# Own-column weights among the last key tiles, and five slots for the rows added to the scores

### What does this kernel compute?

```python
h = rms_norm(x, attn_norm_g)                       # 512 x 2048
(q_n, kc, vc, ks, vs, kw, vw, g_n,
 q_f, k_f, v_f, f_l, m_a, m_b) = split(h @ w_in)
y_nsa = nsa_attention(...)    # 8 heads: compressed, selected and window branch, a bias per head on the scores
y_fox = fox_attention(...)    # 8 heads: a decay row per head on the scores
merged = sigmoid(m_a) * (y_nsa @ w_branch_nsa) + sigmoid(m_b) * (y_fox @ w_branch_fox)
x = x + merged @ w_out
u, v = split(rms_norm(x, ffn_norm_g) @ w_up)
x = x + (gelu(causal_dwconv(u)) * v) @ w_down
out = rms_norm(x, final_norm_g)
```

### What was edited?

Each half of the last eight key tiles is followed by one half of an own tile, so 16 of the 56 own halves move to among the keys and 40 stay behind them. The 4 attention steps of the key stage now span both kinds; the other 28 lie over the 40 halves that are left. The rows get five slots, each with its own semaphore; the two new slots lie in memory that the keys' inputs held. One extra ring slot for own halves is given up for them (`MORE1` 4 to 3), seven late loads instead of six are issued among the own halves, and the last late slots are taken in another order.

```diff
-HALVES += both([("key", i_) for i_ in range(8, N_KEY)] + [("own", j_) for j_ in range(EARLY_OWN, N_OWN)])
+WITH_KEYS = 16
+more_ = both(("own", j_) for j_ in range(EARLY_OWN, N_OWN))
+for n_, half_ in enumerate(both(("key", i_) for i_ in range(8, N_KEY))):
+    HALVES += [half_, more_[n_]]
+KEYS_END = len(HALVES)
+HALVES += more_[WITH_KEYS:]
...
-N_KEY_PIECES = sum(HALVES[n_][0] == "key" for n_, _ in PIECES)
+N_KEY_PIECES = sum(n_ < KEYS_END for n_, _ in PIECES)
...
-TAIL = LAST_HALF["key", N_KEY - 1] + 1
-IN_H = 6
-LATE_AT = {TAIL + 6 + 7 * i_: i_ for i_ in range(5)}
-LATE_AT[TAIL + 48] = 5
-MORE1, MORE_FROM = 4, TAIL + RING1
+TAIL = KEYS_END
+IN_H = 7
+LATE_AT = {TAIL + 4 + 6 * i_: i_ for i_ in range(5)}
+LATE_AT[TAIL + 36] = 5
+LATE_AT[TAIL + 39] = 6
+MORE1, MORE_FROM = 3, TAIL + RING1
...
-ROWS = 3
+ROWS, ROWS_FIXED = 5, 3
+def row_loaded(i):
+    return 16 * (i // ROWS + 1)
...
-                                                         40 * KB, 48 * KB, SPLIT_AT + 8 * KB * SPLIT1, P_AT])]
+                                                         40 * KB, SPLIT_AT + 8 * KB * SPLIT1, 48 * KB, P_AT])]
+    bias_h = at("bias_h", 52 * KB, [P, ROWS - ROWS_FIXED, SEQ])
...
+            if n == 11:
+                sp.wait_ge(logit_ok, N_STEPS)
...
-        pool.dma_start(bias[0:Q], bias_rows(0, ROWS)).then_inc(bias_in, 16)
-        for i in range(ROWS, 2 * HEADS):
-            pool.wait_ge(logit_ok, row_free(i - ROWS))
-            pool.wait_ge(bias_in, 16 * (i - ROWS + 1))
-            source = bias_rows(i, 1) if i < HEADS else bass.AP(after_dram, (i - HEADS) * SEQ, [[0, Q], [1, SEQ]])
-            row = bias[0:Q, i % ROWS:i % ROWS + 1, :] if i < HEADS else bias[0:Q, i % ROWS, :]
-            pool.dma_start(row, source).then_inc(bias_in, 16)
+        for i in range(2 * HEADS):
+            if i == ROWS_FIXED:
+                pool.wait_ge(kv_used, ORD[LAST_HALF["key", N_KEY - 1]] + 1)
+            if i >= ROWS:
+                pool.wait_ge(logit_ok, row_free(i - ROWS))
+            source = bias_row(i) if i < HEADS else bass.AP(after_dram, (i - HEADS) * SEQ, [[0, Q], [1, SEQ]])
+            pool.dma_start(row(i), source).then_inc(row_in[i % ROWS], 16)
```

More of the change, by code:

```diff
@@ L256, in build @@
     BIAS_AT = used[0]
-    bias = place("bias", [P, ROWS, SEQ])
+    bias = place("bias", [P, ROWS_FIXED, SEQ])
     q_t = place("q_t", [P, 2 * HEADS, Q])
@@ L344, in sem @@
         return ctx.enter_context(nc.semaphore(name))
-    xo_in, cols_in, fl_in, ident_in, tab_in, mask_in, w2_in, bias_in, r_out = (
-        sem(n) for n in ("xo_in", "cols_in", "fl_in", "ident_in", "tab_in", "mask_in", "w2_in", "bias_in", "r_out"))
+    xo_in, cols_in, fl_in, ident_in, tab_in, mask_in, w2_in, r_out = (
+        sem(n) for n in ("xo_in", "cols_in", "fl_in", "ident_in", "tab_in", "mask_in", "w2_in", "r_out"))
+    row_in = [sem(f"row_in{i}") for i in range(ROWS)]
     after_ps, after_ok, after_out, foxb_ok = sem("after_ps"), sem("after_ok"), sem("after_out"), sem("foxb_ok")
@@ L384, in build, with row @@
     block = ctx.enter_context(nc.Block())
+    def row(i):
+        slot = i % ROWS
+        return bias[0:Q, slot, :] if slot < ROWS_FIXED else bias_h[0:Q, slot - ROWS_FIXED, :]
     def ring1_slot(n):
@@ L428, in _ @@
             if n == MORE_FROM:
-                sp.wait_ge(kv_used, ORD[TAIL - 1] + 1)
+                sp.wait_ge(kv_used, ORD[LAST_HALF["key", N_KEY - 1]] + 1)
             if n in LATE_AT:
@@ L432, in _ @@
                     sp.wait_ge(score_done, N_NSA)
+                if LATE_AT[n] == 6:
+                    sp.wait_ge(pv_done, PV_NSA)
                 late_load(LATE_AT[n])
@@ L439, in _ @@
         for n in range(IN_H, len(LATE)):
-            if n == 6:
-                sp.wait_ge(pv_done, PV_NSA)
             if n == 7:
@@ L842, in split_high @@
             elif o >= SPLIT1:
-                act.wait_ge(kv_used, ORD[TAIL - 1] + 1)
+                act.wait_ge(kv_used, ORD[LAST_HALF["key", N_KEY - 1]] + 1)
             A(w_hi[b][:], ring1[slot][:], ACT.Copy).then_inc(kv_hi, 1)
@@ L1185, in _ @@
         dve.wait_ge(gates_ok, 1)
-        dve.wait_ge(bias_in, 16)
         def fox_bias(h):
@@ L1191, in fox_bias @@
             i = HEADS + h
-            dve.wait_ge(bias_in, 16 * (i - ROWS + 2))
-            V.tensor_tensor(bias[0:Q, i % ROWS, :], bias[0:Q, i % ROWS, :], mask[0:Q, :], ALU.add).then_inc(foxb_ok, 1)
+            dve.wait_ge(row_in[i % ROWS], row_loaded(i))
+            V.tensor_tensor(row(i), row(i), mask[0:Q, :], ALU.add).then_inc(foxb_ok, 1)
         def finish(a):
@@ L1225, in logits @@
                 w = N_CMP if b == CMP else SEQ
-                if b == CMP and h >= ROWS:
-                    dve.wait_ge(bias_in, 16 * (h - ROWS + 2))
-                row = bias[0:Q, (h if b != FOX else HEADS + h) % ROWS, :]
+                if b == CMP:
+                    dve.wait_ge(row_in[h % ROWS], row_loaded(h))
+                added = row(h if b != FOX else HEADS + h)
                 if b == FOX:
                     dve.wait_ge(foxb_ok, h + 1)
-                shift = row[:, CMP_BLOCK - 1::CMP_STRIDE] if b == CMP else row
+                shift = added[:, CMP_BLOCK - 1::CMP_STRIDE] if b == CMP else added
                 ins = V.tensor_tensor_reduce(out=p_sb[0:Q, a % 2, 0:w], in0=pb[SCORE_BANKS[a % 2]][0:Q, 0:w], in1=shift, scale=1.0,
@@ L1385, in _, with bias_row @@
         pool.wait_ge(r_out, 16)
-        def bias_rows(h0, n):
-            return bass.AP(r_dram, h0 * R_LEN, [[1, Q], [R_LEN, n], [1, SEQ]])
+        def bias_row(h):
+            return bass.AP(r_dram, h * R_LEN, [[1, Q], [1, SEQ]])
         pool.wait_ge(after_ok, 1)
```

### Where does the old version spend its time?

How to read it: one execution, slowest core, us unless ns; L and a number is a source line. 1 busy time by engine, 2 the same in 40 slices (tenths; PEclk the granted TensorE clock), 3 DMA queues, 4 the chain that set the end, 5 groups by cost and what they waited for, 6 DMA issues and landing times.

```text
span 1118.3 us, 12194 instructions; the slowest of 8 cores (1085.7 to 1118.3 us)
## 1 busy us (share of the span) xinstructions
PE 1032.3 (92%) x4572; PEld 684.3 (61%) x4572; DVE 713.0 (64%) x971; ACT 605.5 (54%) x763; POOL 15.4 (1%) x32
## 2 busy tenths in 40 slices
PE   4889998999999999989987999899999998999895
PEld 3666777777777788645555565555555554555453
DVE  2561222343333333477877998799989888878886
ACT  3731322343333322366665887787777676667674
POOL 1100000000000000000000000000000000000000
PEclk9977877999999999989998999899999999999998
DMA  8830645444555332599994899999999999999992
GB/s 266 239 130 21 159 140 171 138 147 167 169 160 174 124 99 81 132 323 311 296 293 175 291 327 329 338 340 333 336 338 334 335 343 336 331 341 335 333 356 93
DMA packets 50453, 270.77 MB, mean 242 GB/s; under 512 B 6263, under 2 KB 6519, under 8 KB 28185
## 3 DMA queue, kind: packets, MB, share of 16 engines
q1 hardware_dynamic: 46976, 256.40, 69.5%
q10 hardware_dynamic: 1805, 9.68, 2.8%
q0 software_dynamic: 1616, 3.94, 1.5%
HBM read 269.43 MB, written 0.56 MB: 241 GB/s over the span
## 4 chain that ended last, share of the span: by engine, by line
PE 57%; DMA 30%; DVE 7%; ACT 3%; issue 2%; SPq 0%; ACTq 0%; DVEq 0%; POOLq 0%
DMA ring<-in_w_up_v 18%; PE bank L467 14%; PE bank L468 13%; PE bank L469 13%; DMA ring<-in_w_own 5%; PE bank L536 4%; PE bank L538 4%; PE bank L537 4%; DVE w_lo L1248 3%; DMA bias<-after_dram 3%; DMA x<-in_x_all 3%; PE bank L499 2%; DVE w_lo L1085 1%; DMA ring<-in_w_key 1%; ACT w_hi L953 1%
## 5 line engine op out<-in xcount | busy, mean ns | idle before, releaser
L1248 DVE TENSOR_TENSOR w_lo<-ring,w_hi 128x1024 fp32r<-128x1024 f32 x328 | 384.9, 1220 | 58.1 <-ACT w_hi L953 56.3
L953 ACT ACTIVATE w_hi<-ring 128x1024 fp32r<-128x1024 f32 x328 | 332.8, 1052 | 71.7 <-PE bank L469 31.7
L1085 DVE TENSOR_TENSOR w_lo<-ring,w_hi 128x1024 fp32r<-128x1024 f32 x152 | 185.0, 1221 | 233.6 <-ACT w_hi L844 232.9
L844 ACT ACTIVATE w_hi<-ring 128x1024 fp32r<-128x1024 f32 x152 | 158.2, 1055 | 264.8 <-PE bank L469 94.8
L467 PE MATMUL bank<-w_hi,ho_hi 128*66 128x512 f32 (+1 forms) x608 | 251.6, 414 | 22.7 <-DVE w_lo L1085 17.4
L468 PE MATMUL bank<-w_lo,ho_hi 128*66 128x512 f32 (+1 forms) x608 | 242.5, 399 | 0.0
L469 PE MATMUL bank<-w_hi,ho_lo 128*66 128x512 f32 (+1 forms) x608 | 242.3, 399 | 0.0
L467 PEld LDWEIGHTS bank<-w_hi,ho_hi 128*66 128x66 f32 (+1 forms) x608 | 84.2, 139 | 91.0 <-DVE w_lo L1085 25.5
L467 PE MATMUL bank<-h_hi,w_hi 128*128 128x512 f32 x256 | 108.3, 423 | 29.1 <-DVE h_lo L1080 15.3
L469 PEld LDWEIGHTS bank<-w_hi,ho_lo 128*66 128x66 f32 (+1 forms) x608 | 83.8, 138 | 59.3 <-issue 2.1
L468 PEld LDWEIGHTS bank<-w_lo,ho_hi 128*66 128x66 f32 (+1 forms) x608 | 84.3, 139 | 54.3 <-issue 5.6
(11 more groups left out here) (200 smaller groups left out, 813.1 us busy)
## 6 DMA issues: line engine op xcount, KB each, us to landing
ring<-in_w_own SPq DMA_DIRECT2D x96, 512.0 KB, 6.7
ring<-in_w_up_u SPq DMA_DIRECT2D x44, 1024.0 KB, 30.9
ring<-in_w_up_v SPq DMA_DIRECT2D x44, 1024.0 KB, 32.5
ring<-in_w_down SPq DMA_DIRECT2D x44, 1024.0 KB, 32.8
ring<-in_w_key SPq DMA_DIRECT2D x32, 512.0 KB, 4.9
ring<-in_w_out SPq DMA_DIRECT2D x16, 1024.0 KB, 18.7
ring<-in_w_val SPq DMA_DIRECT2D x24, 512.0 KB, 4.5
ring<-in_w_bra SPq DMA_DIRECT2D x8, 1024.0 KB, 13.4
```

Of the source, the lines that this page charges most:

```text
L844: A(w_hi[b][:], ring1[slot][:], ACT.Copy).then_inc(kv_hi, 1)
L953: A(w_hi[b][:], ring2[slot][:, HALF * (n % 2):HALF * (n % 2) + HALF], ACT.Copy).then_inc(late_hi, 1)
L1085: V.tensor_tensor(w_lo[b][:], ring1[ring1_slot(n)[0]][:], w_hi[b][:].bitcast(F32), ALU.subtract).then_inc(kv_lo, 1)
L1248: V.tensor_tensor(w_lo[b][:], ring2[slot][:, HALF * (n % 2):HALF * (n % 2) + HALF], w_hi[b][:].bitcast(F32), ALU.subtract).then_inc(late_l ...
```

### How fast was the old version?

| what | value |
|---|---|
| median of 3 runs | 1111.24 us |
| the profiled execution's own time | 1120.31 us |
| its span on the slowest core (core 2) | 1118.3 us |
| spans of the eight cores | 1085.7 to 1118.3 us |
| TensorE matmul busy | 1032.3 us (92%) |
| VectorE busy | 713.0 us (64%) |
| ScalarE busy | 605.5 us (54%) |
| bytes moved, mean rate | 270.77 MB, 242 GB/s |
| loads of own columns | 96 of 512.0 KB, median 6.7 us to landing |
| chain that ended last, by engine | PE 57%, DMA 30%, DVE 7%, ACT 3%, issue 2% |
| of that, rows loaded from `after_dram` | 3% |

### What was expected?

The prediction took the remainder behind the keys as transfer-bound: 25 us of transfers moved for 21 us of TensorE work nets 4 us, plus 10 us of idle transfer time, sum 14 us, giving 1097 us, range 1083 to 1109 us.

### Faster or slower?

The kernel now needs 0.57% less time.

| kernel | median | runs | ratio to before, 95% interval |
|---|---|---|---|
| before | 1111.6 us | 14 | 1 |
| changed | 1103.59 us | 14 | 0.9943 [0.9916, 0.9970] |

The change makes the kernel 0.57% faster, about 6.3 us of 1111.6, where 14 us had been forecast. The ratio compares undisturbed runs alone, so it isn't the quotient of the two medians. The profiled execution took 1114.51 us; its slowest core is core 6, with a span of 1112.5 us.

The account below looks back on a forecast made before the run.

Parts of the forecast that it names:

- 4 us net for the new order: Remainder behind the keys, taken as transfer-bound: 25 us of transfers moved under the keys minus 21 us of added TensorE work.
- 10 us of the transfers' idle time at the handover to the late weights: Between 580 and 620 us: somewhat over half of 18 us idle transfer time comes back through five slots and earlier weights.
- waits for split weights: Stage of the own columns: TensorE waits 17.4 us in all for split weights, which arrive late behind their loads.
- TensorE's added work in the key stage: Key stage: 16 own halves, six matmuls of 0.22 us each per half, make it 21 us longer.
- The transfers moved under the keys: Key stage: 16 x 512 KB, 8.4 MB or 25 us at 333 GB/s, move into time when the queue was idle.
- The second reckoning of the forecast: Listed stretches of the own stage: TensorE's own idle time there, 13 us, gives the same size as the 14 us sum.
- the reload costs 8.06 us each time: Just ahead of the 580 us gap: the chain runs through reloading a row added to the scores, 8.06 us each time.
- the two terms add up: Whole change: 4 us net from moved transfers and 10 us of idle transfer time sum to 14 us gained.
- The way named for a slower kernel: Own stage: softmax chain sets the step, 1.43 halves each instead of 2; about 1130 us; slower by over 1%: 0.06.

### Why the forecast had the right sign and was too large

The forecast was a sum of two terms: 4 us net for the new order (25 us of transfers moved into idle time, for 21 us more of TensorE work in the key stage), and 10 us of the transfers' idle time at the handover to the late weights, which the five slots would give back. The measured gain is 6.3 us (0.9943). Timed once more, beside the kernels that take it apart, the same kernel had 0.9902 [0.9854, 0.9950], about 11 us, and that interval holds the 0.987 of the forecast. So how far the sum was off is known badly; which step failed is read from the kernels with one part alone.

**The main cause of the gain is the five slots for the rows.** With the new order and the old rows the kernel took 1.0039 [0.9981, 1.0096] of the time before; the slots added to that order bring it to the 0.9943 and 0.9902 of the whole change. With the slots and the old order it took 0.9921 [0.9878, 0.9963] in the rounds that gave 0.9902 for both, and 0.9974 [0.9931, 1.0018] in an earlier timing. The lost ring slot and the other order of the late slots were also in the kernel with the old rows, so they don't make the gain; more slots and a semaphore for each row weren't taken apart.

In the kernel before, GpSimd waited for one row to land before it asked for the next, and in the last eight attention steps five such landings, 5.4 to 8.1 us each, followed one another on the chain that ended last. Behind the last of them, 8.06 us from 579.71 us on, stood VectorE, and the split weights that TensorE waited for stood behind it (start, length, what; kernel before, core 2):

```profile
573.73 5.46 DMA bias<-after_dram
...
587.80 0.69 DVE bias L1193
588.49 1.15 DVE w_lo L1085
```

So a part of the waits for split weights, which the prediction put down to late loads, came from the rows: with the slots alone they fell from 13.7 to 8.7 us (medians of eight cores, from the first of the last key tiles to the last attention product). With more slots and a semaphore for each the rows are there ahead. Seven of the last eight steps took 39.7 us before, 36.5 us with the order alone, 32.1 us with the slots alone and 30.3 us with both. The Trainium skill, page "DMA: Bandwidth & Descriptors", section "Issuing engines are not separate DMA queues", says that transfers started by different engines run on the same DMA engines and interleave. The trace fits it: the rows, which GpSimd issues, took 5 to 8 us while weight loads kept the engines at a share of 0.80 to 1.01 (560 to 580 us), and 2.5 us each for the last two, issued near 590 us, as the share went down to 0.34 (590 to 600 us).

**Why these steps set the time.** Behind the handover the kernel is bound by transfers nearly to its end (share 1.00 at 333 GB/s from 640 to 800 us and 1.00 at 336 GB/s from 800 to 960 us, before and after), and the transfers can't start on the bulk of the late weights before memory is free. The thirteenth late load goes where the softmax rows lie, and is issued at the end of the last attention product: 243.8 us after the first of the last key tiles before the change, 239.3 us after it. By then all earlier loads have landed, some 5 us earlier, and the DMA engines stand idle. From this moment to the end it takes 502.5 us before and 501.8 us after, and 495 to 499 us in the runs with one part or both on one chip, so the end follows from it. A kernel that made the ninth load wait for that product too had 31.3 us of idle transfers, 10.0 us more than the changed kernel on the same chip, and ended 14.9 us later (1.0057 of the time before, against 0.9943 and 0.9902). The Trainium skill, page "Perfetto Trace Analysis", section "Optimization Strategy", says that repeated gaps on the engine that should be saturated can mean that there isn't memory for the next tile. Here the gap isn't repeated along the kernel but comes at one handover, 14 to 31 us in all, and the queue's waits name the product that frees the memory.

**Point by point.**

- TensorE's added work in the key stage: right. Forecast 21 us, measured 113.6 - 91.8 = 21.8 us.
- The transfers moved under the keys: right as a movement. The last window of the key stage went from a share of 0.01 to 0.48, and TensorE's waits for split weights in the own stage from 17.4 to 0.9 us on the slowest core.
- That this nets 4 us: wrong, and the first step that failed. It counted bytes, as if everything behind the keys were bound by transfers. Up to the last attention product it is TensorE, busy for 224.1 us of the 243.8 before and for 224.6 us of 243.9 with the new order alone. That order only moved its work, and turned one wait into another: 13.7 us for split weights became 1.8 us, 3.9 us for the rows of probabilities that the softmax hands on became 15.1 us, with fewer halves beside each step. All its waits together were 19.3 us and then 18.0 us. So the product came no sooner, and 4 us net (0.9964) lies outside the measured 1.0039 [0.9981, 1.0096]. The transfers saved were handed back as a longer gap: 25.0 us idle instead of 22.3, and 21.3 us instead of 15.1 where the slots are in both kernels.
- That the slots return 10 us of the gap: the mechanism was right and the term too large for the whole change. Alone they cut the transfers' idle time from 22.3 to 13.9 us, 8.4 us. Together with the new order, which lengthens the gap, idle time fell by 2.9 us only, to 19.4; from the order alone to both it fell from 25.0 to 21.3 us. The second reckoning of the forecast, 13 us of TensorE's idle time, took it that all of it would go: TensorE's waits up to the last product fell by 4.6 us, from 19.3 to 14.7.
- That the reload costs 8.06 us each time: that is one row of the chain, and its longest. The five in a row there took 5.4 to 8.1 us.
- That the two terms add up: not shown, and the traces speak against it. Both act on the same moment. With both, the thirteenth load came 4.5 us sooner; with the slots alone 8.4 us sooner. These differences are from executions that weren't made side by side, and one kernel differs by 3 us between two of them (239.3 and 236.3 us); on one chip it was 236.3 us with both and 235.9 us with the slots alone, and TensorE's waits up to it 14.1 us in both.
- The way named for a slower kernel, the softmax chain setting the pace with fewer halves beside each step: it was there in a mild form. With both parts TensorE waited 12.1 us for the softmax instead of 3.9 us, and 0.9 us for split weights instead of 13.7. The pace wasn't that of before: the own stage, from the keys' end to the last split of an own half, shrank from 136.6 to 108.6 us (medians of eight cores).

What stays open: whether the new order adds anything once the slots are there. The intervals 0.9854 to 0.9950 and 0.9878 to 0.9963 overlap almost entirely, and going by the scatter of the runs the difference of 2 us could be some 6 us off to either side (an estimate). Open too is why late load 13 came 8 us sooner with the slots alone, where TensorE's waits fell by 5.0 us: its busy time, too, was 3 us shorter (220.8 us).

### What carries over to other kernels?

Work moved into idle transfer time brought nothing here by itself, as the transfers don't run through afterwards. Before counting bytes, look in the load queue's own waits for the load that can't be issued until compute frees its memory; the moment of that release, and not the bytes ahead of it, set the transfer-bound end here. Then find what bounds the way to the release, here TensorE's work and its waits, and shorten that: letting small row loads run ahead, and not one behind the other, was worth more than 8.4 MB of weights loaded early.

### What was not expected of the hardware?

Which core is slowest was decided long before the change acts. In the changed kernel's profiled execution core 6 ran its matmuls between 80 and 120 us at a mean granted clock of 0.75, core 4 at 0.96; their key stages began 367.2 and 349.3 us after the start, and their spans were 1112.5 and 1083.4 us. The windows of 80 to 120 us, core 6 first:

```profile
80.00:120.00 40.00, 40.00 (x193) 29.17 (x194) 8.41 (x10) 5.10 (x6) 0.00 (x0) 0.75 0.22 59
```
```profile
80.00:120.00 40.00, 39.56 (x220) 28.25 (x220) 10.09 (x15) 11.53 (x14) 0.00 (x0) 0.96 0.32 104
```

18 of the 29 us between the two cores lie before the stage that was changed, in a part of the kernel that is the same in both versions. Up to there the mean granted clock was 0.89 on core 6 and 0.97 on core 4, and 1460 and 1459 matmuls kept TensorE busy for 337.4 and 318.3 us. Behind it both had 0.98. Such a spread hides an effect of 6 us in a single execution; counting from the first instruction of the changed stage, core by core, takes it out.
